# Four groups of two tiles for the own half's projection of u, and its weights issued in two steps

## The diff under test

The own half's groups are now tiles (0, 1), (2, 3), (4, 5), (6, 7), where they were tiles (0 to 3), (4, 5), (6, 7). A group begins when its last tile lies in `hT`; the first group's uses wait for the weight blocks, one by one. Blocks 0 and 1 are issued at the landing of tile 1, blocks 2 to 7 at that of tile 3's first half. The order of steps on all five engines is a new table; its first part is shown.

```diff
--- before.py
+++ after.py
@@ -40,11 +40,11 @@
 XIN_OF = [0, 1, 2, 3, 0, 1, 2, 0, 1]
 XS_OF = [(0, 1, 4, 5)[i % 4] for i in range(9)]
 
-UGROUPS = ((3, 0, 4), (5, 4, 2), (8, 6, 2))
+UGROUPS = ((1, 0, 2), (3, 2, 2), (5, 4, 2), (8, 6, 2))
 
 NFAR, SLOTS = 4, 6
 
-U_USES = [(g, m) for g in (0, 1) for m in range(8)] + [("edge", 0)] + [(2, m) for m in range(8)] + [("far%d" % f, m) for f in range(NFAR) for m in range(8)]
+U_USES = [(g, m) for g in (0, 1, 2) for m in range(8)] + [("edge", 0)] + [(3, m) for m in range(8)] + [("far%d" % f, m) for f in range(NFAR) for m in range(8)]
 U_BANKS = 4
 S3 = ((0, 342), (342, 684), (684, 1026))
 
@@ -507,7 +507,7 @@
 def u_taken(k, n):
 
     g, m = U_USES[n]
-    s = k.sig("aU") if g in (0, 1, 2) else k.sig("vU")
+    s = k.sig("aU") if g in (0, 1, 2, 3) else k.sig("vU")
     return s.sem, s.of("ev", g, m)
 
 
@@ -524,7 +524,7 @@
                     ins = e.matmul(pb[:, 32 * mm:32 * mm + 32], lhsT=k.wus[:, mm, q, :], rhs=k.hTe[:, q, :], start=q == 0, stop=q == 15)
                 if mm < 7:
                     yield
-        elif g in (0, 1, 2):
+        elif g in (0, 1, 2, 3):
             i, j0, nj = UGROUPS[g]
             if m == 0:
                 e.wait_ge(aN.sem, aN.of("ev", i, 0))
@@ -552,13 +552,13 @@
 def act_u(k):
     e, aU, pU, vU = k.nc.scalar, k.sig("aU"), k.sig("pU"), k.sig("vU")
     for n, (g, m) in enumerate(U_USES):
-        if g in (0, 1, 2):
+        if g in (0, 1, 2, 3):
             _, j0, nj = UGROUPS[g]
             e.wait_ge(pU.sem, pU.of(g, m))
             e.copy(out=k.ubuf[:, m, j0:j0 + nj, 2:130],
                    in_=k.ps[2 + n % U_BANKS][:, 0:128 * nj].rearrange("p (j n) -> p j n", j=nj)).then_inc(aU.up("ev", g, m), 1)
             yield
-            if g == 2:
+            if g == 3:
                 e.wait_ge(aU.sem, aU.of("ev", g, m))
                 e.wait_ge(vU.sem, vU.of("side", 0))
                 store_u(k, e, 0, m)
@@ -581,7 +581,7 @@
     yield
     two = lambda v: v.rearrange("p (j n) -> p j n", j=2)
     for n, (g, m) in enumerate(U_USES):
-        if g in (0, 1, 2, "edge"):
+        if g in (0, 1, 2, 3, "edge"):
             continue
         f = int(g[3:])
         e.wait_ge(vQ.sem, vQ.of("rn", f))
@@ -1954,8 +1954,10 @@
 
 def pool_w(k):
     e = k.nc.gpsimd
-    e.wait_ge(k.sig("d_xin3").sem, k.sig("d_xin3").of(3))
     for m in range(8):
+        if m in (0, 2):
+            d = k.sig("d_xin%d" % (1, 3)[m // 2])
+            e.wait_ge(d.sem, d.of((1, 3)[m // 2]))
         e.dma_start(out=flat(k.wus[:, m, :, :]), in_=k.w_in[m]).then_inc(k.sig("d_wus%d" % m).landing(m), 16)
         yield
 
@@ TURNS, first turns of pe, act, pool and sp @@
     "pe":
-        "N14 U1 N2 U5 N1 U2 N1 U1 N1 U2 N1 U1 N1 U4 Q1 U13 Q1 U10 Q1 U17 Q1 U18 P1 U1 P1 U3 P1 U2 P1 U1 S2 U1 S2 U2 S2 U3 P1 U2 P1 U3 S2 U1 S1 U1 S2 U1 S1 U2 "
+        "N10 U1 N1 U1 N1 U2 N2 U2 N1 U1 N1 U4 N1 U2 N2 U2 N2 U4 Q1 U9 Q1 U10 Q1 U24 Q1 U16 P1 U2 P1 U2 P1 U1 P1 U6 P1 U9 S2 U1 S2 U1 S2 U8 S2 U1 S2 U1 S2 P1 U1 "
...
     "act":
-        "N21 U3 N1 U1 N2 U2 N1 P1 N1 U1 N1 U1 N2 U2 Q2 N1 U2 Q2 U1 X1 U1 X1 U2 X1 R1 Q3 X1 U1 Q1 U2 X1 U2 X1 U2 R1 U2 Q1 U2 Q1 U2 Q1 U2 Q1 U1 X2 P1 Q2 P2 X1 R1 "
+        "N15 U1 N1 U1 N2 U3 N3 U2 N1 U1 N3 U1 N1 U2 P1 N1 U1 N1 U1 N1 Q1 U1 Q2 N1 U1 Q1 U1 X1 U1 X1 U2 X1 R1 U1 Q1 U1 Q2 U1 Q1 U1 X1 U1 X1 R1 Q1 X1 U1 Q1 U2 Q1 "
...
     "pool":
-        "E6 W8 D63 M1 D1 M1 D1 M1 D1 M1 D2 M30 O104 ",
+        "E6 W8 D63 M1 D1 M1 D3 M1 D1 M31 O104 ",
     "sp":
-        "N25 S17 D7 S4 D8 S4 D3 S2 D3 S1 D10 S1 D3 M1 D1 M5 D1 M1 D1 M5 D9 M1 D4 M36 F18 O11 ",
+        "N25 S17 D6 S4 D8 S4 D4 S2 D4 S1 D8 S1 D3 M1 D1 M1 D1 M2 D1 M1 D1 M1 D1 M1 D1 M5 D4 M1 D7 M36 F18 O11 ",
```

## The program it belongs to

```python
h = rms_norm(h_stream, g_mix_pre)                   # (B, L, 2048), L = 16 + 2048
proj = h @ w_in                                     # -> u_s | x_c | b_c | c_c | gl_s | gl_c
y_s = s5_bidirectional(u_s, ...)                    # two complex diagonal scans over L
y_s = gelu(y_s)
y_s = (y_s * sigmoid(y_s @ w_glu + b_glu)) @ w_s_up
v = centred_dwconv3(c_c * x_c, conv_w, conv_b)
y_c = (b_c * v) @ w_c_up
merged = sigmoid(gl_s + gb_s) * y_s + sigmoid(gl_c + gb_c) * y_c
h_stream = h_stream + rms_norm(merged @ w_o, g_mix_post)
gate, up = split(rms_norm(h_stream, g_ffn_pre) @ w_ffn_in)
h_stream = h_stream + rms_norm((silu(gate) * up) @ w_ffn_out, g_ffn_post)
```

## The kernel as it stood

| | before |
|---|---|
| median of 3 runs | 1866.63 us (1806.34 to 1916.17) |
| the profiled execution's own time | 1804.64 us |
| its span, slowest core (core 6) | 1803.5 us |
| PE busy | 1744.5 us (97%) |
| DVE busy | 697.5 us (39%) |
| ACT busy | 515.4 us (29%) |
| DMA, mean over the span | 121 GB/s |
| granted TensorE clock, by core | 0.994 to 0.998 |

### Profiler output for the unedited kernel

One profiled execution on the slowest core, in us unless ns is written; L12 is line 12 of the kernel. 1 busy time (PEld: TensorE's weight loads), 2 busy tenths in 40 slices (PEclk: granted clock), 3 DMA queues, 4 the chain that ended last, 5 costly groups with the idle time before them and its releaser, 6 DMA issues.

```text
span 1803.5 us, 26665 instructions; the slowest of 8 cores (1795.7 to 1803.5 us)
## 1 busy us (share of the span) xinstructions
PE 1744.5 (97%) x9871; PEld 869.8 (48%) x10024; DVE 697.5 (39%) x870; ACT 515.4 (29%) x971; POOL 120.1 (7%) x262
## 2 busy tenths in 40 slices
PE   5999999999999899999999999999999999999998
PEld 3686555544444344444544444444444444444443
DVE  4577898898887114417510101010101010101023
ACT  5774666565655120015400000000000000101010
POOL 1000000000000011000000000000000000000000
PEclk9999999999999999999999999999999999999999
DMA  9637444456757869856944445464554422434457
GB/s 235 195 115 148 79 86 84 72 120 125 149 111 148 200 114 228 218 127 192 255 80 71 81 83 103 71 115 84 100 102 84 80 36 68 90 65 80 81 150 226
DMA packets 90541, 218.65 MB, mean 121 GB/s; under 512 B 34672, under 2 KB 35312, under 8 KB 86160
## 3 DMA queue, kind: packets, MB, share of 16 engines
q0 software_dynamic: 31744, 121.71, 39.5%
q1 hardware_dynamic: 55504, 90.07, 16.7%
q10 hardware_dynamic: 3168, 5.15, 0.8%
HBM read 302.29 MB, written 36.24 MB: 188 GB/s over the span
## 4 chain that ended last, share of the span: by engine, by line
PE 88%; DMA 3%; issue 3%; SPq 2%; ACT 2%; DVE 1%; POOL 0%; ACTq 0%; DVEq 0%; POOLq 0%
PE ps L1592 34%; PE ps L1129 19%; PE ps L1599 17%; PE ps L1424 5%; PE ps L541 3%; PE ps L1325 3%; PE ps L535 2%; SPq L1823 2%; PE ps L1319 2%; DMA wus<-w_in 1%; PE ps L1291 1%; PE ps L941 1%; DMA xin<-xseq 1%; DMA gs_d<-keep 0%; PE ps L850 0%
## 5 line engine op out<-in xcount | busy, mean ns | idle before, releaser
L1592 PE MATMUL ps<-hN,wf 128*128 128x512 bf16 x2759 | 605.1, 379 | 3.0
L1592 PEld LDWEIGHTS ps<-hN,wf 128*128 128x128 bf16 x2816 | 275.4, 98 | 331.8
L1129 PE MATMUL ps<-hT,wr 128*128 128x512 bf16 (+1 forms) x1887 | 379.9, 354 | 10.5 <-ACT keep L1191 7.2
L1599 PE MATMUL ps<-wfo,agr 128*128 128x512 bf16 x1380 | 302.6, 379 | 1.5
L1129 PEld LDWEIGHTS ps<-hT,wr 128*128 128x128 bf16 x1920 | 181.6, 98 | 180.9 <-issue 14.8
L1675 DVE TENSOR_TENSOR agr<-ps,sgt 128x512 bf16<-128x512 f32 x88 | 60.8, 691 | 536.7 <-PE ps L1592 536.7
L1599 PEld LDWEIGHTS ps<-wfo,agr 128*128 128x128 bf16 x1408 | 137.8, 98 | 166.1
L1642 ACT ACTIVATE sgt<-ps 128x512 f32<-128x512 f32 x88 | 52.3, 597 | 536.2 <-PE ps L1592 536.1
L1424 PE MATMUL ps<-wo,mgd 128*128 128x512 bf16 x500 | 111.0, 379 | 1.3 <-DVE mgd L1393 0.6
L1684 DVE TENSOR_TENSOR facc<-ps,gp2a 128x512 f32<-128x512 f32 x24 | 16.6, 692 | 212.2 <-ACT sqj L1651 212.2
L1651 ACT ACTIVATE sqj<-ps 128x512 bf16<-128x512 f32 x32 | 19.1, 597 | 267.9 <-PE ps L1599 267.9
(11 more groups left out here) (213 smaller groups left out, 1364.2 us busy)
## 6 DMA issues: line engine op xcount, KB each, us to landing
wf<-w_ffn_in POOLq DMA_DIRECT2D x88, 512.0 KB, 5.1
wr<-w_in POOLq DMA_DIRECT2D x52, 512.0 KB, 6.3
wfo<-w_ffn_out POOLq DMA_DIRECT2D x16, 1408.0 KB, 9.8
xb<-xT SPq DMA_DIRECT2D x16, 512.0 KB, 4.7
yc_d<-keep SPq DMA_DIRECT2D x32, 256.0 KB, 3.3
yr<-yc_d SPq DMA_DIRECT2D x32, 256.0 KB, 9.6
wo<-w_o POOLq DMA_DIRECT2D x16, 512.0 KB, 14.1
xr<-xseq SPq DMA_DIRECT2D x16, 512.0 KB, 8.7
```

What stands on the lines that cost most here:

```text
L1129: ins = e.matmul(d_bank(k, name)[:, 0:hi - lo], lhsT=w[:, q, :], rhs=src[:, q, lo:hi], start=q == 0, stop=q == nk - 1)
L1592: ins = e.matmul(k.ps[n % 6][:], lhsT=w[:, q, :], rhs=k.hN[:, q, 512 * blk:512 * blk + 512], start=q == 0, stop=q == 15)
L1599: ins = e.matmul(k.ps[t][:], lhsT=k.agr[:, 11 * kc + q, 128 * t:128 * t + 128], rhs=k.wfo[kc][:, q, :], start=kc == 0 and q == 0, stop=kc ...
```

## Timing with the edit

Slower: a run takes 0.53% more time than it did.

| | before | after |
|---|---|---|
| median of the timed runs | 1807.16 us (6 runs) | 1817.3 us (6 runs) |
| ratio after/before | | 1.0053 (95%: 1.0029 to 1.0077) |
| profiled execution | 1804.64 us | 1815.03 us |
| spans of the cores | 1795.7 to 1803.5 us | 1807.4 to 1813.7 us |
| far groups begin on TensorE (L541), mean of 8 cores | 96.8 us | 107.8 us |

The kernel became slower by 0.53%. (Two of the first three executions of before, at 1916.17 and 1866.63 us, and one of after, at 2079.43 us, in which the cores of one die showed a lower clock, are not in the ratio.) Of the 12.7 us by which the FFN begins later, 11.0 us are there when the own half's projection of u is done.

A forecast was written before the change was run, and what follows sets the result against it. The DMA engines were taken to set the pace where the change acts. The profiled 1804.64 us plus 7 us minus 1 us made about 1811 us; with timed runs beginning 2 us higher, 1812 us was predicted, from 1800 to 1885.

The forecast's parts named there:

- the bytes are the same: Loads of u's weight blocks: the change moves the same bytes as before, so only the early start is gained.
- the early start: TensorE's first uses of u's weights: two blocks of work, 3.8 us at most, move into idle time ahead of 31.58 us.
- the second pass: TensorE's uses for tiles 2 and 3: 8 x 1.9 = 15.3 us of the old work now waits for block 7.
- the term for the last block: Landing of weight block 7: earlier issue of blocks 0 and 1 brings it from 58.6 us to about 53 us.
- the forecast's own sum: End of the pass over tiles 2 and 3: 53 + 1.9 + 15.3 = 70 us, against near 63 us before.
- The give-back of 1 us: TensorE's later waits for ScalarE, 7.2 us in two places, may give back one or two; 1 us was taken.
- The strongest way to the other side: Block 7 lands by 45 us, TensorE starts at 24 us and waits little; time 1801 us, no separate chance given.

## Review

### Why the prediction was right in direction and too small in size

**The main cause, shown.** The order of the uses makes TensorE starve while the weight blocks of u land, and leaves half of the first four tiles' work behind the last block. In the kernel before, a block fed four tiles, 3.8 us of matmuls, and blocks landed nearly at that pace: TensorE waited 0.6 us at most. After, it feeds two tiles, 1.9 us; the waits are 8.2 to 12.3 us, and when the last block lands, at 57.2 us, eight uses for tiles 2 and 3 are still to be done. On the slowest core the far groups begin 51.5 us after the first use of that block, at 57.33 and 108.85 us; before, the block landed at 58.6 us and they began 38.5 us later. 13.0 us more work behind it, less 1.3 us of earlier start, is the 11.8 us by which they begin later.

Two kernels with the weights issued late and the old turns show it without the rest of the change. With this order alone put into the old kernel the time rose by 0.78% (0.59 to 0.97%) and the far groups began at 112.2 us in the mean instead of 96.8 us; with the same small matmuls alternating by block the time was within 0.1% of before (ratio 1.001, 0.9996 to 1.0024) and they began at 98.4 us. From the landing of the last block to the far groups it is, in the mean of the cores, 38.5 us before, 51.7 us after, 51.9 us with this order alone and 38.0 us with the uses alternating.

**The direction and the mechanism** were forecast: the bytes are the same, 4.19 MB, the early start is bounded by two blocks of 1.9 us, and the second pass stands behind the last block. All three are in the trace.

**The size was not.** The forecast was 6 us on the profiled execution and 4.8 us by its 1812 us against the timed 1807.16 us; measured were 10.4 us and 10.1 us. The step that failed is the term for the last block: the earlier issue of blocks 0 and 1 was to bring it from 58.6 us to about 53 us, an estimate without a working, and it came at 57.2 us (56.0 us in the mean of the cores). The DMA engines are full from 10 to 58 us in both kernels: weights and x together take 99.8% of their time before and 99.7% after. An earlier issue changes who is served, and the sum to be moved stays.

With 57.2 us in the forecast's own sum, 57.2 + 1.9 + 15.3 makes 74.4 us, where 70 us was forecast. The trace has 75.9 us: the nine uses took 16.0 us instead of 17.2 us, but 2.5 us of transposes of later tiles stood between them, which the sum left out. (Before, the same four tiles were done at 62.4 us, for which the forecast took 63 us.)

The weights' share of the engines from 19 to 25 us rose from 14.0% to 73.9%, and that of x fell from 85.7% to 28.1%. The Trainium skill, "DMA: Bandwidth & Descriptors", section "Issuing engines are not separate DMA queues", says that transfers begun by different engines end up on the same 16 DMA engines and interleave. The trace agrees, by these shares.

**A second cost was missed.** The early blocks push back the loads of x. ScalarE's pass over tile 4 begins at 34.2 us instead of 24.2 us. With the early issue alone in the old kernel the time rose by 0.43% (0.30 to 0.55%) and the far groups began at 107.9 us in the mean, because tile 4's transposes stand ahead of the first use and waited 11.68 us. In the kernel after, TensorE's turns put uses ahead of these transposes, and it no longer waits for them. The two costs don't add up: alone in the old kernel they put the start of the far groups off by 11.1 us and by 15.4 us, and the change, which has both, by 11.0 us. With the weights issued late again the kernel after was at 1.0069; the order of uses was left, and with it waits of 10.3 to 14.3 us for blocks. With alternating uses and the early issue it was at 1.0062; there TensorE waited 7.36 us on one core for a copy that stands behind the late load of tile 4, and 4.29 us more because ScalarE's turns were not fitted to that order. The change itself was at 1.0053, and the three intervals overlap.

**The give-back of 1 us did not come the way it was argued.** It was said that later waits of TensorE for ScalarE would absorb some. On the slowest core these waits, for the tile keep, grew from 7.2 to 13.0 us. From the far groups to the FFN the cores took 782.8 us after and 781.1 us before in the mean, and 782.3 to 784.6 us in the experiments, with the old turns and the new. On the two slowest cores alone, core 6 before and core 4 after, this stretch is 1.6 us shorter after (784.2 against 785.8 us), and so the FFN begins 10.2 us later on them and 12.7 us later in the mean. Single profiles don't settle a difference of this size; that the forecast's term looks right on the slowest core is luck.

**The new table of turns** does not explain the loss. Two kernels with the order of the change and late issue, one with each table, began the far groups at 109.3 us with the new table and at 112.2 us with the old one, at ratios of 1.0069 and 1.0078. What the new table does with the old order of uses stays open.

**The strongest way to the other side,** block 7 by 45 us, did not happen: over all cores of the kernel after and of the runs with early issue the earliest landing is 54.8 us. It would have needed the engines to have had room.

### What to carry to other kernels

When operands arrive at the pace of the DMA engines, give each one all its work before the next: count the work that is left at the landing of the last operand, since that, and not the first start, sets the end. Where the engines are full, an earlier issue is a change of places; look at which load falls back and what stands behind it in each engine's fixed order. Splitting the group cost nothing that could be measured here when the uses alternated by operand.

### What the runs showed of the hardware that was not expected

- Weights loaded with a cast by GpSimd's queue took more than half of the engines from loads issued by SyncE: from 18 to 58 us, 60.6% of the packet time against 40.0% for 4.19 MB and 4.88 MB written (core 6, before). Per MB written a weight block costs 1.8 times as much. The program declares its source as float32, so twice the bytes are read; whether that is the reason no run shows.
- While the blocks landed, the 16 matmuls of 256 columns took 1.91 us on core 4 of the kernel after in half of the passes, but 3.57, 3.57, 2.77 and 3.38 us in four, three of them behind waits of 1.6 to 3.8 us. For the one at 49.4 us the granted clock reads 0.55, about the lower of the two levels, 1.2 of 2.4 GHz; for those at 26.8 and 32.8 us it reads 1.00, so the rows don't show why they are slow. The Trainium skill, "TensorE: Matmul & The Clock Gate", section "HAM oscillation — how this bites in real kernels", tells of a kernel whose TensorE falls to the slow clock in every wait for DMA; here one pass in eight is at the slow clock by the clock's row. With 84 useless matmuls in the waits three of the four slow passes of this core were gone, and the last block's first use began at 57.27 us, where it had begun at 57.33 us.
